# A two-layer decoder trunk: GpSimd's token sums of the down pairs start behind VectorE's first batch, and two sums of a batch change places

**Profile.** The page is one execution under the profiler, slowest core; times in us unless marked ns, Lnnn a source line. Parts: engine busy times, 40 slices in busy tenths (PEclk is TensorE's granted clock), DMA queues, the critical chain, the costliest instruction groups (busy, mean ns, idle before and its releaser), DMA issues.

```text
span 1721.1 us, 28599 instructions; the slowest of 8 cores (1718.8 to 1721.1 us)
## 1 busy us (share of the span) xinstructions
PE 1664.6 (97%) x8428; PEld 781.5 (45%) x8428; DVE 1126.2 (65%) x2013; ACT 597.5 (35%) x1069; POOL 671.8 (39%) x836
## 2 busy tenths in 40 slices
PE   5898999999999999999999999999999999999998
PEld 2443455544444444454444444444454444444443
DVE  4655667576665656576666666666776757768658
ACT  4357786321403304322222222223342133332334
POOL 3313566500000000367677677777882002304002
PEclk9999999999999999999999999999999999999999
DMA  9722022241313302343214225125113122221304
GB/s 229 124 43 41 14 34 42 39 76 25 56 25 68 58 16 38 52 67 59 39 30 86 36 30 87 33 31 86 21 39 53 25 50 50 38 50 26 62 1 196
DMA packets 67284, 93.50 MB, mean 54 GB/s; under 512 B 46400, under 2 KB 46656, under 8 KB 67136
## 3 DMA queue, kind: packets, MB, share of 16 engines
q0 software_dynamic: 16704, 60.82, 21.6%
q1 hardware_dynamic: 50144, 30.76, 7.2%
q10 hardware_dynamic: 288, 0.10, 0.0%
HBM read 133.60 MB, written 8.39 MB: 82 GB/s over the span
## 4 chain that ended last, share of the span: by engine, by line
PE 90%; DVE 4%; issue 3%; ACT 1%; POOL 1%; DMA 1%; DVEq 0%; POOLq 0%; ACTq 0%; SPq 0%
PE pm L933 53%; PE pm L943 27%; PE pm L1154 4%; PE pm L1218 1%; PE pm L1213 1%; PE pm L938 1%; DVE h L1411 1%; PE pm L1209 1%; DMA h<-x 1%; ACT junk L1256 0%; DVE hnT L1443 0%; PE pm L1200 0%; DVE arena L1757 0%; DVE arena L1481 0%; DVE arena L1431 0%
## 5 line engine op out<-in xcount | busy, mean ns | idle before, releaser
L933 PE MATMUL pm<-wring,arena 128*128 128x512 bf16 (+1 forms) x1792 | 413.7, 379 | 0.2 <-issue 0.2
L1411 DVE TENSOR_TENSOR h<-pm,h 128x512 f32<-128x512 f32 x416 | 282.9, 687 | 167.9 <-PE pm L933 159.6
L933 PE MATMUL pm<-hnT,wring 128*128 128x512 bf16 (+1 forms) x1408 | 325.4, 384 | 10.9 <-DVE hnT L1443 7.9
L1773 POOL DMA_DIRECT2D wring<-wtiles x116 | 64.6, 563 | 643.4 <-PE pm L943 411.5
L933 PE MATMUL pm<-wring,hnT 128*128 128x512 bf16 x1280 | 299.9, 379 | 0.0
L933 PEld LDWEIGHTS pm<-wring,arena 128*128 128x128 bf16 (+1 forms) x1792 | 174.3, 98 | 206.8 <-issue 1.0
L943 PE MATMUL pm<-hnT,wring 128*128 128x512 f16 x960 | 235.9, 379 | 3.6 <-DVE pm L1613 1.3
L933 PEld LDWEIGHTS pm<-hnT,wring 128*128 128x128 bf16 (+1 forms) x1408 | 137.8, 99 | 175.5 <-issue 20.9
L933 PEld LDWEIGHTS pm<-wring,hnT 128*128 128x128 bf16 x1280 | 122.0, 98 | 132.9
L1613 DVE TENSOR_TENSOR pm<-pm,arena 128x512 f32<-128x512 f32 x80 | 55.9, 699 | 147.2 <-PE pm L943 147.2
L943 PEld LDWEIGHTS pm<-hnT,wring 128*128 128x128 f16 x960 | 93.1, 98 | 119.5 <-issue 9.8
(11 more groups left out here) (155 smaller groups left out, 2192.0 us busy)
## 6 DMA issues: line engine op xcount, KB each, us to landing
wring<-wtiles POOLq DMA_DIRECT2D x116, 512.0 KB, 7.7
h<-x SPq DMA_DIRECT2D x16, 512.0 KB, 10.0
out<-arena SPq DMA_DIRECT2D x16, 512.0 KB, 2.7
arena<-arena SPq DMA_TRANSPOSE x80, 2.4
xn<-positions SPq DMA_DIRECT2D x4, 256.0 KB, 3.6
arena<-ret_norm_w SPq DMA_DIRECT2D x4, 256.0 KB, 7.8
wring<-norm_final_w SPq DMA_DIRECT2D x1, 512.0 KB, 10.3
smask<-c_smask SPq DMA_DIRECT2D x1, 256.0 KB, 14.5
```

The lines of the kernel that those rows point to most:

```text
L933: mm = eng.matmul(out, lhsT=lhs[i], rhs=rhs[i], start=i == 0, stop=i == n - 1)
L1411: bk.release(eng.tensor_tensor(out=hs, in0=bk.of(*use)[:, :], in1=hs, op=ALU.add), *use)
L1773: w_in[slot(tag)].mark(eng.dma_start(out=to, in_=dr["wtiles"][issued]), by=16)
```

**Starting point.**

| | before |
|---|---|
| time, median of 3 runs | 1723.42 us (1723.02 to 1882.44) |
| the profiled execution: its own time | 1722.87 us |
| its span, slowest core (all cores 1718.8 to 1721.1) | 1721.1 us |
| TensorE busy | 1664.6 us (97%) |
| VectorE busy | 1126.2 us (65%) |
| ScalarE busy | 597.5 us (35%) |
| GpSimd busy | 671.8 us (39%) |
| granted TensorE clock, all cores | 0.994 to 0.996 |
| the chain that ended last | TensorE 90%, VectorE 4% |

**Computes.**

```python
for layer in range(DEPTH):                      # DEPTH = 2, D_MODEL = 1024, SEQ = 2048
    hn = rmsnorm(h, norm_mix_w[layer])
    if layer % 2 == 0:
        ...                                     # gated short convolution beside HGRN2, one output projection
    else:
        ...                                     # multi-scale retention, output projection
    h = h + mix
    hn = rmsnorm(h, norm_ffn_w[layer])
    gate, up = jnp.split(hn @ ffn_w_in[layer], 2, axis=-1)      # FFN_HIDDEN = 2816
    h = h + (jax.nn.silu(gate) * up) @ ffn_w_out[layer]
return rmsnorm(h, norm_final_w)
```

**Modification.** GpSimd waits, ahead of every sum that it makes, until VectorE has made sum 3 of batch 0 of the same group. And the step list now has sum 2 ahead of sum 1 in the batches that GpSimd makes. What is computed stays the same.

```diff
--- before.py
+++ after.py
@@ -510,7 +510,7 @@
                 yield ("d6", key)
                 yield from behind_last(l)
                 if p % 2 == 0:
-                    yield from down_sums(l, gi, b + 1, (0, 1, 2, 3))
+                    yield from down_sums(l, gi, b + 1, (0, 2, 1, 3))
                 if p == T // 2 - 2:
                     yield from weight_sums(l, next(i for i, c in enumerate(chunks(l)) if c[1] == gi + 1), (2, 3))
                 flow[l] = [("pair", key), flow[l][0]]
@@ -1840,6 +1840,7 @@
                     pool.wait_ge(gexp_ok, gexp_ok.at(4 * (n // TPG) + 3))
                     st_ok.mark(eng.tensor_tensor(out=st4[n % 2], in0=U4[:, :, :], in1=G[:, :, n:n + 1].to_broadcast([128, 4, 128]), op=ALU.mult), n)
             elif s[0] == "dsum" and s[3] > 0:
+                pool.wait_ge(*dsum_done(s[1], s[2], 0, 3))
                 dsum_pool.mark(token_sums(eng, pool, *s[1:]), *s[1:])
             elif s[0] == "rotary" and s[2] % 2 == 1:
                 _, G_, part = s
```

**Estimate beforehand.** VectorE's chain was taken to bound the start of both groups of down pairs. The sums win 3.7 us at most, line 1618's product takes 0.4 us back, leaving 3.3 us: from 1723.4 to 1720.1 us, range 1717.8 to 1722.3.

**After the run.** The kernel needs nearly the same time, 0.3% less.

| | before | after |
|---|---|---|
| time, median | 1723.02 us | 1717.57 us |
| runs | 9 | 9 |
| ratio, 95% interval | | 0.997 (0.9959 to 0.998) |
| the profiled execution: its own time | 1722.87 us | 1717.94 us |
| its span, slowest core | 1721.1 us | 1716.2 us |

The kernel became 5.4 us faster, 0.3%, and the interval lies clear of 1. The time is 0.2 us under the lower end of the forecast range (1717.8 us), and the gain is larger than the 3.3 us that were forecast.

The account below looks back on a forecast made before the run.

Parts of the forecast that it names:

- the turned order: GpSimd's second batch, sum 2 ahead of sum 1: only helps the product that reads the third sum; no size given.
- the product of line 1618: VectorE's product, 2.11 us before, should meet a GpSimd sum again, a little earlier in it; takes some 0.4 us back.
- VectorE's chain at the start of each group: Both groups of down pairs: the wait that ends last at the start lies on VectorE, not on TensorE.
- the gain from the sums: VectorE's first-batch sums without GpSimd beside them: 2.3 us in the first group, 1.4 us in the second, 3.7 us at most.
- TensorE's stalls before the first pair's last product: About 3.1 us in the first group and 2.1 us in the second, so both gains from the sums fit into them.
- GpSimd's second batch: Four sums of 1.64 us from 1451.3 end by about 1458.2, some 3 us ahead of the batch's first product.
- the later batches: Batches after GpSimd's second: they wait for products of TensorE and don't change.
- the better case: Line 1618's product slips in between two of GpSimd's sums: gain about 5 us; no chance of its own given.

**Why the gain came, and why it was larger than predicted.**

**The main cause.** In this kernel an operation of VectorE that reads both of its inputs from SBUF and a sum of GpSimd exclude each other. Before the change GpSimd made the second batch's sums while VectorE made the first's, on the path to TensorE's next products: two of VectorE's sums took 1.39 and 1.99 us in the first group and one took 1.99 us in the second. With GpSimd held back they take 0.55 us, and TensorE's stretch from the first pair's first product to its last went from 12.82 to 9.75 us and from 11.43 to 9.40 us, together 5.1 us, beside 5.4 us measured. With the wait alone the kernel took 1718.0 us beside 1723.2 us of the kernel before; with the turned order alone it took 1722.7 us. And with the wait in place, but two needless copies of a sum put back on GpSimd into the time in which VectorE makes its sums, it took 1720.7 us: sums of 1.40 and 1.99 us in the first group and of 1.99 us in the second again, and half of the gain gone, though TensorE waited for none of GpSimd's sums. So it is what runs beside VectorE that costs, not when the second batch is ready.

**The exclusion, in the rows.** These are of the kernel before, first group (start us, duration us):

```profile
1451.10 1.77 POOL L895 TENSOR_TENSOR arena<-arena 128x768 f16<-128x768 f16 x1
...
1452.83 1.96 POOL L897 TENSOR_TENSOR wring<-wring,arena 128x768 f16<-128x768 f16 x1
...
1458.23 1.27 DVE L1653 TENSOR_TENSOR h<-pm,h 128x512 f32<-128x512 f32 x2
```

Before the change GpSimd's second sum ran from 1451.10 to 1452.87; VectorE's sum 3 was begun at 1451.29 and ended at 1453.28, 0.41 us behind the other's end. GpSimd's third sum, in turn, begun at 1452.83 with VectorE's sum still under way, took 1.96 us instead of 1.64. The product of line 1618, too, ended 0.55 us behind the sum that it met, before the change (begun at 1455.00, 2.11 us) and after it (begun at 1452.83, 1.36 us). Operations of VectorE with one input in PSUM are not touched: after the change a pair of additions to `h` at 1454.12 lay wholly beside a sum of GpSimd and took 1.28 us for both, as against 1.27 us for such a pair at 1458.23 before the change, with GpSimd idle. The Trainium skill, "SBUF — State Buffer", sections "SBUF: two separate sides" and "Who interferes with whom", says that VectorE and GpSimd share one pair of SBUF ports as an exclusive lock held for the whole instruction, and that a VectorE tensor_tensor contends when both inputs lie in SBUF and not when at most one does. The trace agrees on both counts, by the 1.99 us against 0.55 us and by the 1.28 us, but the start that a row shows isn't quite the moment that counts: with GpSimd's new wait moved behind its others, the product of line 1618 began 0.08 us before the end of a sum and took its usual 0.68 us.

**What the prediction had right.** It placed the limit on VectorE's chain at the start of each group, took GpSimd's sums as the reason, and sized the gain from the sums at 3.7 us; it measured 0.84 + 1.44 + 1.44 = 3.7 us. It put TensorE's stalls before the first pair's last product at 3.1 and 2.1 us, and nearly all of these were won (3.07 and 2.03). It gave the turned order no share in the time, and with the order alone the kernel took 1722.7 us beside 1723.2 us.

**Two readings that cost nothing.** The prediction had GpSimd's second batch end some 3 us ahead of its first product. It ended at 1458.9, about 1 us behind that product's start, since TensorE too had come 3 us forward. No product waited, for each reads one sum only, and the nearest, which reads the last sum, began 3 us after it (the second row holds two products, and it is the first):

```profile
1457.26 1.63 POOL L898 TENSOR_TENSOR wring<-arena,wring 128x768 f16<-128x768 f16 x1
...
1461.84 1.46 PE L1154 MATMUL pm<-wring 128*128 128x512 f16 x6
```

And the later batches did not stay quite as they were: the third had begun behind a product of TensorE, 2.90 us after the first pair's last product, and now began right behind the second batch, 3.50 us after it. Nothing waited for that either.

**Where it missed: the product of line 1618.** The prediction said that this product, which had taken 2.11 us beside a sum of GpSimd, would meet one again a little earlier in that sum, which would take some 0.4 us back, for 3.3 us in all. It did meet one, but late in its course: it took 1.36 us instead of 2.11 in the first group and 1.35 instead of 1.93 in the second. That term is +1.3 us, not -0.4. With the 3.7 us of the sums it makes 5.0 us, and 5.1 were won. The error was in where within a sum the product would fall, and the prediction's own figures told otherwise. It had GpSimd's first sum run from 1451.3, so to about 1452.9, and VectorE 2.3 us ahead of its old time, so the product at 1455.00 - 2.3 = 1452.7: near the end of that sum and not at the start of one. By the 0.55 us that the product ends behind a sum, it would have taken some 0.8 us. In fact GpSimd began its sums 0.88 us behind VectorE's sum 3 and not 0.3 us, so that the product met the first sum about its middle and took 1.36 us. With the new wait moved behind GpSimd's other waits, GpSimd began 0.15 us after sum 3, the product took 0.68 us, and the kernel took 1718.07 us in one execution. To forecast this term needs the start of both engines' operations to a few tenths of a microsecond. The prediction named the better case, a gain of about 5 us, but not as its forecast, and its range ended 0.2 us above the measured time. Had the product met no sum at all, TensorE's own pace would have let through only 0.2 us more.

**Where the gain ends.** With GpSimd waiting for that product too, the product took 0.68 us and the kernel 1717.9 us, as with the wait alone (1718.0 us) within the noise: the stretches shrank by 0.09 and 0.10 us only. TensorE has no wait left there but the 0.4 us for the first sum of the first group, which no rule for GpSimd's sums can take away. Whether it can be shortened in another way wasn't tried.

**What to carry to other kernels.**

When an operation of VectorE takes two to four times as long in some places as in others of the same shape, look at what GpSimd does in those microseconds; if the slow one reads both inputs from SBUF and stands on the path, hold GpSimd's work back until it is done, as long as that work has slack (here 3 us between the last of GpSimd's sums and the product that reads it). Count the gain along the whole chain behind the first hindered operation, up to TensorE's own pace, and not only in the operations that the wait is aimed at: here a quarter of it came from a product further on.

**What was not expected of the hardware.**

A wait costs GpSimd time even when it was met long ago. With the new wait ahead of the others of a sum (by the code up to a dozen for the hidden columns and some for the buffer, of which those that an earlier wait covers are left out), GpSimd began 0.88 us behind the event, in both groups; with it behind them, 0.15 and 0.14 us. How many waits are left, and what one costs, wasn't measured. Where this engine should start promptly on an event, the wait for it belongs last; here that was worth nothing to the kernel's time.
